# Rotating the halves of queries and keys: four VectorE products of 32 partitions in place of a TensorE product

### What does this kernel compute?

```python
def rope(x, pos):
    half = HEAD_DIM // 2
    ...
    x1, x2 = xf[..., :half], xf[..., half:]
    return jnp.concatenate([x1 * cos - x2 * sin, x2 * cos + x1 * sin], axis=-1).astype(x.dtype)
...
def a_mixer(hn, pos, caches, w_in, q_g, k_g, w_out):
    qkv = (hn @ w_in).reshape(n, T, 3, N_GROUPS, A_HEADS, HEAD_DIM)
    for g, (window, dil) in enumerate(A_GROUPS):
        q = rope(rms_norm(qkv[:, :, 0, g], q_g[g]), pos)
        k = rope(rms_norm(qkv[:, :, 1, g], k_g[g]), pos)
        v = qkv[:, :, 2, g]
        ...
```

### What does the change do?

The table of sines in mixer A gets a sign by partition: plus in the first half of a head's 64 features, minus in the second. The TensorE product with `rot32` is left out. VectorE takes `qg` from SBUF and makes four products of 32 partitions each; each writes to the partitions of the other half, and the sign comes with the sine. They wait for ScalarE's copy and no longer for TensorE's pair of products. TensorE no longer waits for `rot_read` before the sum of squares, and ScalarE waits for the rotation two pieces back before it writes `qg` again, since the buffer is now read by the rotation. Mixer B keeps its TensorE rotation.

```diff
--- before.py
+++ after.py
@@ -145,7 +145,7 @@
     inv = (10000.0 ** (-np.arange(HD // 2) / (HD // 2))).astype(np.float32)
     ang = (pos[None, :] * inv[i % (HD // 2), None]).astype(np.float32)
     c[:, C_COS:C_COS + W] = np.cos(ang[:, TOKEN_AT].astype(np.float64))
-    c[:, C_SIN:C_SIN + W] = np.sin(ang[:, TOKEN_AT].astype(np.float64))
+    c[:, C_SIN:C_SIN + W] = np.sin(ang[:, TOKEN_AT].astype(np.float64)) * np.where(i % HD < HD // 2, 1, -1)[:, None]
     c[:, C_LIVE:C_BCOS] = (np.arange(W - NH, W) >= start)[None, :]
     c[:, C_BCOS:C_BCOS + NB] = np.cos(ang[:, W - NB:].astype(np.float64))
     c[:, C_BCOS + NB:C_END] = np.sin(ang[:, W - NB:].astype(np.float64))
@@ -1070,21 +1070,16 @@
                     pe.wait_ge(proj_out, job_no("main", p, step[2]) + 1)
                     if t:
 
-                        pe.wait_ge(rot_read, t)
                         pe.wait_ge(ln_done, t)
                     else:
                         pe.wait_ge(prepared, 3)
                     if step[2] == 0:
 
                         pe.wait_ge(vs_out, 1)
-                    for bank, m, of in ((ROT, rot32, qg), (SSQ, blk32, sq)):
-                        mm = pe.matmul(ps[:, bank, 0:n], m, of[t % 2][:, 0:n], start=True, stop=True)
-                    mm.then_inc(aux_done, 1)
+                    pe.matmul(ps[:, SSQ, 0:n], blk32, sq[t % 2][:, 0:n], start=True, stop=True).then_inc(aux_done, 1)
                 elif kind == "small":
                     g = step[2]
                     pe.wait_ge(xs_set, 1)
-                    if g == 0 and p:
-                        pe.wait_ge(rot_read, NPIECE * PAIRS)
                     for k in range(KC):
                         u = v_unit(p, g) + k // 4
                         mm = product(pe, ps[0:12, ROT, 0:VW], [x[:, k, g, :] for x in (xs_hi, xs_lo)],
@@ -1230,6 +1225,7 @@
 
                         act.wait_ge(aux_done, t - 1)
                         act.wait_ge(s1_ready, t - 1)
+                        act.wait_ge(rot_read, t - 1)
                     g = PIECES[i][1] + (3 if PIECES[i][0] == "k" else 0)
                     act.activation(sq[t % 2][:, 0:n], ps[:, job % 2, 0:n], ACT.Square)
                     act.activation(qg[t % 2][:, 0:n], ps[:, job % 2, 0:n], ACT.Copy, scale=head_g[:, g:g + 1]) \
@@ -1295,9 +1291,12 @@
                 elif kind == "rt":
                     t, (_, _, where, n) = NPIECE * p + step[2], PIECES[step[2]]
                     x = s1[t % 2][:, 0:n]
-                    v.wait_ge(aux_done, t + 1)
-                    v.tensor_tensor(shaped(s2[:, 0:n], where), shaped(ps[:, ROT, 0:n], where), region(rope[:, 1, :], where),
-                                    ALU.mult).then_inc(rot_read, 1)
+                    v.wait_ge(proj_out, job_no("main", p, step[2]) + 1)
+                    for quarter in range(4):
+                        of, to = [slice(32 * i, 32 * i + 32) for i in (quarter, quarter ^ 1)]
+                        ins = v.tensor_tensor(shaped(s2[to, 0:n], where), shaped(qg[t % 2][of, 0:n], where),
+                                              region(rope[of, 1, :], where), ALU.mult)
+                    ins.then_inc(rot_read, 1)
                     v.wait_ge(s1_ready, t + 1)
                     v.wait_ge(rot_read, t + 1)
                     v.tensor_tensor(x, x, s2[:, 0:n], ALU.add).then_inc(s1_sum, 1)
```

### What does the profiler show before the change?

One profiled execution on the slowest core, in us unless ns is written; L12 is line 12 of the kernel. 1 busy time (PEld: TensorE's weight loads), 2 busy tenths in 40 slices (PEclk: granted clock), 3 DMA queues, 4 the chain that ended last, 5 costly groups with the idle time before them and its releaser, 6 DMA issues.

```text
span 911.8 us, 17465 instructions; the slowest of 8 cores (907.8 to 911.8 us)
## 1 busy us (share of the span) xinstructions
PE 868.3 (95%) x6837; PEld 803.3 (88%) x6837; DVE 402.3 (44%) x1196; ACT 384.0 (42%) x899; POOL 281.4 (31%) x158
## 2 busy tenths in 40 slices
PE   2899999999999999999998999999999899999998
PEld 1889998879888888888988999999999777999998
DVE  1750245453544456433006677774103665354510
ACT  3740455544555556432225544444432455233300
POOL 1610343222212323320034788888870000000000
PEclk9999999999999999999999999999999979999999
DMA  6821644121221323240038455556655940688820
GB/s 189 246 58 54 170 137 119 55 85 55 94 79 52 103 69 96 89 108 1 2 112 263 142 186 186 179 177 199 189 186 167 325 162 2 219 294 296 297 85 15
DMA packets 41051, 126.33 MB, mean 139 GB/s; under 512 B 5463, under 2 KB 13297, under 8 KB 39466
## 3 DMA queue, kind: packets, MB, share of 16 engines
q1 hardware_dynamic: 39338, 113.56, 39.6%
q10 hardware_dynamic: 1536, 11.13, 4.3%
q0 software_dynamic: 96, 0.52, 0.4%
HBM read 121.16 MB, written 15.69 MB: 150 GB/s over the span
## 4 chain that ended last, share of the span: by engine, by line
PE 89%; DVE 4%; ACT 3%; issue 2%; DMA 1%; SPq 0%; ACTq 0%; DVEq 0%
PE ps L628 17%; PE ps L629 16%; PE ps L630 16%; PE ps L1600 9%; PE ps L1118 7%; PE ps L1081 5%; PE ps L1628 4%; PE ps L1188 4%; PE ps L1932 2%; PE ps L1869 2%; PE ps L2108 2%; PE ps L1150 2%; DVE arena L661 1%; DMA norm_g<-in_norm_g 1%; PE ps L671 1%
## 5 line engine op out<-in xcount | busy, mean ns | idle before, releaser
L628 PE MATMUL ps<-xh,w_hi 128*128 128x260 f32 (+3 forms) x720 | 212.0, 294 | 2.1 <-DVE xl L1357 1.6
L629 PE MATMUL ps<-xl,w_hi 128*128 128x260 f32 (+3 forms) x720 | 203.8, 283 | 0.0
L630 PE MATMUL ps<-xh,w_lo 128*128 128x260 f32 (+3 forms) x720 | 203.8, 283 | 0.0
L623 POOL TENSOR_TENSOR w_lo<-w_raw,w_hi 128x1024 fp32r<-128x1024 f32 x39 | 95.7, 2457 | 185.8 <-ACT w_hi L619 185.8
L628 PEld LDWEIGHTS ps<-xh,w_hi 128*128 128x128 f32 x720 | 135.8, 189 | 5.9 <-issue 4.6
L629 PEld LDWEIGHTS ps<-xl,w_hi 128*128 128x128 f32 x720 | 136.0, 189 | 0.9
L630 PEld LDWEIGHTS ps<-xh,w_lo 128*128 128x128 f32 x720 | 135.8, 189 | 0.0
L1382 POOL TENSOR_TENSOR arena<-arena,rope 128x260 f32<-128x260 f32 (+2 forms) x48 | 39.4, 821 | 107.9 <-ACT arena L1235 107.0
L623 POOL TENSOR_TENSOR w_lo<-arena,w_hi 128x1024 fp32r<-128x1024 f32 x26 | 63.0, 2433 | 18.2 <-ACT w_hi L619 18.2
L1267 ACT ACTIVATE arena<-arena,low 65x908 f32<-65x908 f32 x32 | 33.8, 1056 | 73.5 <-DVE low L1327 41.9
L1299 DVE TENSOR_TENSOR arena<-ps,rope 128x260 f32<-128x260 f32 (+2 forms) x48 | 19.9, 414 | 95.6 <-PE ps L1081 95.5
(11 more groups left out here) (269 smaller groups left out, 1966.4 us busy)
## 6 DMA issues: line engine op xcount, KB each, us to landing
w_raw<-in_weights SPq DMA_DIRECT2D x73, 512.0 KB, 4.0
late_f<-in_weights SPq DMA_DIRECT2D x64, 512.0 KB, 5.7
arena<-in_weights SPq DMA_DIRECT2D x51, 512.0 KB, 4.2
out_cache<-in_cache ACTq DMA_DIRECT2D x23, 356.0 KB, 3.7
arena<-in_x SPq DMA_DIRECT2D x4, 512.0 KB, 10.0
out_v_a<-arena SPq DMA_DIRECT2D x2, 1024.0 KB
out_cache<-in_cache ACTq DMA_DIRECT2D x7, 292.0 KB, 3.7
arena<-in_cache SPq DMA_DIRECT2D x21, 64.0 KB, 3.1
```

Of the source, the lines that this page charges most:

```text
L623: eng.tensor_tensor(ring_lo[a_slot(u)], raw(u), ring_hi[a_slot(u)].bitcast(F32), ALU.subtract).then_inc(w_lo_dve if lo_on_dve(u) else w_lo ...
L628: pe.matmul(out, w[0], x[0], start=first, stop=False)
L629: pe.matmul(out, w[0], x[1], start=False, stop=False)
L630: return pe.matmul(out, w[1], x[0], start=False, stop=last)
```

### How fast was the old version?

| | |
|---|---|
| Median of 3 runs | 913.94 us (913.31 to 916.38) |
| The profiled execution's own time | 913.68 us |
| Span of the slowest core (core 2) | 911.8 us |
| Spans of the 8 cores | 907.8 to 911.8 us |
| Busy in the whole span: PE, DVE, ACT, POOL | 868.3, 402.3, 384.0, 281.4 us |
| Busy from 95 to 400 us (mixer A's pairs): PE, DVE, ACT, POOL | 298.52, 146.83, 154.55, 91.18 us of 305.00 |
| Granted TensorE clock in those stretches | 1.00 of full |
| Chain that ended last, share of the span | PE 89%, DVE 4%, ACT 3% |

### Faster or slower?

Run time stayed within half a per cent, up by 0.4%.

The changed kernel takes 917.94 us (median of 8 runs, 916.67 to 918.54) against 914.1 us of the kernel before, measured beside it; the ratio is 1.004 with a 95% interval of 1.0029 to 1.0051. So it is slower by 0.4%, where 897 us was forecast. The profiled execution took 918.54 us, with spans of 907.9 to 916.7 us over the cores.

A forecast was written before the change was run, and what follows sets the result against it. TensorE was taken to bound the kernel from 95 to 400 us, busy 298.5 of 305 us. 914 less 20 for the removed product plus 3 for longer TensorE waits gave 897 us, range 890 to 906.

The forecast's parts named there:

- TensorE bounds the stage, so work taken from it comes back as time: From 95 to 400 us TensorE is busy 298.5 of 305 us; work removed returns as time unless VectorE makes it wait.
- 0.43 us a piece go, about 20 us in all: One of two equal float32 TensorE products in each of 48 pieces goes: 0.43 us a piece, about 20 us gained.
- The sum: Whole kernel: 914 us less 20 for removed TensorE work plus 3 for longer TensorE waits gives 897 us.
- Each of the four keeps the 0.43 to 0.46 us of the full height: VectorE's four products take 0.43 to 0.46 us each, adding 1.3 us a piece, some 62 us in all, mostly in gaps.
- Product and sum end 0.2 us after the factor, so TensorE waits 3 us longer: In the piece shown, VectorE ends at 181.6, 0.2 us after ScalarE's factor; through later masks TensorE waits 3 us longer in sum.
- The clock was put at nothing: TensorE's granted clock was given as 1.00 from 95 to 400 us; the forecast had no term for a change in it.
- At the other side: 941 us, if the added 1.3 us stood ahead of the masks in 36 pieces: VectorE's added work delaying masks in 36 pieces sharing a step with scores costs 47 us against 20 gained; slower: 0.08.
- 894, the estimate for the removal alone: Whole kernel with TensorE's product removed, worth about 20 us, and VectorE's work as before: about 894 us.

### Why was the prediction wrong: the TensorE time came out, and longer waits and the clock behind them took it back?

The change took a TensorE product of 0.43 us out of each of 48 pieces and gave VectorE four products of 32 partitions for one. It was forecast to bring 914 us down to 897; it measured 917.94 against 914.1 us, 0.4% slower.

Some words for what follows. Mixer A goes through four pairs of heads, each with 12 pieces of queries or keys. At a change of pairs TensorE's scores need the last keys, which VectorE writes. The sample token has a tile of scores of its own in each pair, and TensorE waits there for one of VectorE's masks. GpSimd's passes make the low part of each weight, 2.4 to 2.8 us apiece.

The main cause: GpSimd's long passes hold VectorE up, TensorE waits for VectorE, and its clock falls behind such waits. The new products read both operands from SBUF, and one that meets a pass, which also reads SBUF, takes 2.55 us for 0.42. VectorE's scaling of the sample's tile was held in the same way before the change already (2.55 us for 0.41), and with TensorE's product gone ahead of it TensorE waits longer there. TensorE's waits in the pairs grow from 6.1 to 16.8 us, and on the slowest core its granted clock over the second to fourth pair goes from 1.00 to 0.94. With the change in place and those passes cut to 64 of 1024 columns, so that neither is held there, the kernel took 898.0 us; the kernel before with the same cut took 911.4 us. So 13.4 us of the forecast gain are there once the holds are gone. The shorter passes also relieve GpSimd itself, and that share was not separated beyond the 2 to 3 us that the kernel before gained.

Point by point:

- "TensorE bounds the stage, so work taken from it comes back as time." Right in kind. Without long GpSimd passes a pair of heads took 75.7 us with the change and 80.9 us without it, both at full clock.
- "0.43 us a piece go, about 20 us in all." Right in size: 5.2 us for the 12 pieces of a pair. It holds only where no wait stands behind the work. In the sample's scores TensorE already waited 0.94 us for VectorE, and that wait became 1.38 us, longer by just the 0.44 us taken out ahead of it. The sum took all of the removed work as gain and had no step for that.
- "Each of the four keeps the 0.43 to 0.46 us of the full height." Right for the median, 0.42 us, and wrong for the mean, 0.50, and this is where the forecast first fails: 24 of 192 products on the slowest core took over 0.6 us, up to 2.56, together 16 us above 0.43 us each. The product before read one operand from PSUM and ran in 0.43 us throughout; that its source moved to SBUF was seen as a wait that falls away and not as a new way to be held. With four products of which each reads one operand from PSUM, none took over 0.433 us and the kernel took 911.1 us, 7 us less than the change. The Trainium skill states this rule in "SBUF — State Buffer", section "Who interferes with whom": a VectorE instruction with two SBUF inputs contends with a GpSimd instruction that reads SBUF, one with at most one SBUF input, outside VectorE's two-port modes, does not, and the later one waits until the first is through. For the products the traces agree: 2.55 us inside a pass of 2.67 us, against 1.72 us for four products from PSUM that run on into a pass of 2.42 us. That a single tensor input from SBUF is no safeguard for every instruction shows in the scaling of the sample's tile: it has one, and a factor for each partition, and took 2.55 us beside a pass and 0.48 us beside a short one.
- "Product and sum end 0.2 us after the factor, so TensorE waits 3 us longer." This term failed: the waits grew by 10.7 us and not by 3. It was read from one piece in which GpSimd was idle. At a change of pairs the four products take 4.23 us beside GpSimd's pass, the last keys are late, and TensorE waits 1.9 us instead of 0.5. ScalarE in addition waits for the rotation before it rewrites its copy (10.8 us in nine waits), and in the first pair TensorE waits behind it for 1.0 and 2.8 us. Not all of the growth is the products' hold: with one product of full height the waits were 9.7 us, with four from PSUM 11.6 us.
- The clock was put at nothing, without a reason, and is the largest missing term. It stood at 1.00 through the second to fourth pair before and at 0.94 after on the slowest core, over 237.3 us. A mean of 0.94 of two levels means some 28 us at the lower one, and an estimate of 14 us lost. TensorE's busy time says nearly the same: it fell by 2.7 us there where 15.5 us of work were taken out. That it is the clock and not the wait itself shows in one pair on two cores with the same waits: 78.6 us at clock 1.00 and 83.1 us at 0.94, against 81.8 us before. Short matmuls put into the waits, with all waits for data left as they were, gave 911.2 and 911.9 us in place of 917.9. "TensorE: Matmul & The Clock Gate" in the Trainium skill says in "What's actually happening" that a gate sets the clock by how busy TensorE has been, at 1.2 or 2.4 GHz; the rows here agree on the two levels and on a fall after a pause: after a wait of 1.87 us, 0.52 of full over 7 us in which TensorE was busy throughout. The size of the wait does not settle it. In the kernel before, waits of 0.94 us had no fall behind them; with four products from PSUM a wait of 0.61 us had one (0.70 over 4.1 us), and with one product the clock was at 0.53 from 187.0 to 190.5 us on one core with no wait over 0.4 us ahead of it in that pair.
- "At the other side: 941 us, if the added 1.3 us stood ahead of the masks in 36 pieces." It did not come so. With the four products and short GpSimd passes a pair lost nothing to the load, and in the changed kernel only the masks of the sample's scores held TensorE longer than before (4.1 us in three waits, after 2.8). The slower side was reached by a way that was not named.

The terms, on the slowest core of each kernel, from the end of the first pair to the end of the fourth: 36 x 0.43 = 15.5 us out (the three pairs have 36 pieces); TensorE idle 4.7 us before (235.5 less 230.8) and 9.2 us after (237.3 less 228.1), so 4.5 us in; about 14 us of clock in. That makes +3 us, where 235.5 became 237.3, +1.8 us. The first pair and what lies ahead of it went from 142.8 to 144.4 us: there the gain of 5.2 us was lost to 5.7 us more of idle TensorE (28.6 after 22.9) and a clock of 0.97 after 0.98. The rest after mixer A went from 533.5 to 535.0 us.

How the loss splits: with one VectorE product of full height (and no rotation) the kernel took 905.3 us, with four from PSUM, which are never held, 911.1 us. So of the 24 us between 894, the estimate for the removal alone, and 918, about 11 belong to having taken TensorE's product away at all, about 6 to four products instead of one where none is held (with two waits that the bank needs), and about 7 to their hold. The first share goes with the longer wait in the sample's scores and the clock behind it (0.96 to 0.98 from 145 to 360 us on the eight cores, 1.00 before), and with a weight that now comes too late in the first pair (a wait of 3.5 us). The second goes with waits of 0.6 to 0.8 us at the changes of pairs and a clock of 0.94 to 0.97 in that stretch; why it falls there behind such short waits is open. Filling the sample's wait in the kernel with one product brought the second to fourth pair to 220.8 us at full clock, 14.7 us below the 235.5 before, yet the whole took 903.5 to 908.7 us: the stages after mixer A ran 542.2 us at clock 0.97 on one core and 531.6 us at 1.00 on another. What makes the clock fall there on some cores is open.

### What carries over to other kernels?

Before moving work to VectorE, look where its operands lie: here none of 192 products that read PSUM once was held by GpSimd, and one that reads SBUF twice was, for nearly a whole pass. At a hand-over one held product costs more (2.1 us) than three added ones (1.3 us). Look also for instructions that are held already, since a wait of TensorE behind one grows by the TensorE work that is taken out ahead of it. Read a group by its shortest, median and longest, not by its mean, and check a cost estimate on a piece in which the other engine is busy. On a TensorE-bound kernel price a longer wait twice: its own length, and the work done afterwards at half clock (here 4.5 us for a pair with waits of 1.9 and 1.4 us), and do not count work taken out ahead of an existing wait as gain.

### What did the runs show of the hardware?

- A VectorE product of 32 partitions takes as long as one of 128: median 0.42 us at 256 to 260 columns in both forms.
- TensorE waits of 0.5 and 0.94 us within the pairs before had no fall of the clock behind them (1.00 in the whole stretch); with waits of 1.4 and 1.9 us the third pair ran at 0.94 on one core and at 1.00 on another. With VectorE's products reading PSUM a fall came behind a wait of 0.61 us. So the length of a wait alone does not tell whether a fall follows.
- GpSimd's passes also held a VectorE instruction with one tensor from SBUF and a factor for each partition: 2.55 us beside a pass of 2.76 us, 0.48 us beside one of 0.69 us.
- Once TensorE's first pair became shorter, a weight's landing held it up: with VectorE's products reading PSUM, ScalarE waited 4.04 us for a weight to land there, and TensorE 3.4 us behind it. In the kernel before, TensorE's waits show none of it.
